# A two-layer hybrid decoder step: loads of the first stage, rows, states, variance sums and the last scalings in another order

## What was changed

Weight tile 0 waits for no piece of x any more; tile 1 waits for quarter 1 of block 0 and tile 3 for quarter 1 of block 1, where tiles 0 and 3 waited for quarter 2 of these blocks. The squares and rows of the last quarter of block 2 stand ahead of the gate and sigmoid of pair 2, block 0. On SyncE's queue the states of convolution 0 and of the short convolution stand ahead of the copies of pair 0, and those of convolutions 1 and 2 ahead of the copies of pairs 2 and 4. The variance products run behind block 1 of `triple(l, 2)` instead of block 0, and the normed rows follow one block later. In the last stage the scalings of finished blocks come at other steps, the last block's output goes to a buffer of its own in contiguous form, its rows from 11 on take gain and root in one VectorE operation, the last four gates use exp, log and exp in place of sigmoid, the small log that stood behind the last gate is gone, and `yT` no longer holds the 64 columns ahead.

```diff
-END_ROWS = ((0, 4), (4, 4), (8, 4), (12, 2), (14, 2))
-END_AT = {38: (1, 0, 4), 39: (1, 4, 4), 40: (1, 8, 4), 41: (1, 12, 4), 45: (2, 0, 4), 46: (2, 4, 4)}
+END_AT = {39: (1, 0, 4), 40: (1, 4, 4), 41: (1, 8, 4), 42: (1, 12, 4), 45: (2, 0, 4), 46: (2, 4, 2), 47: (2, 6, 2)}
+END_LAST = ((8, 4), (12, 4))
+UNSCALED = 11
+LAST_ROWS = ((0, 4), (4, 4), (8, 3), (11, 3), (14, 2))
+YCUTS = (0, CUT1 - HALO, CUT2 - HALO, W - HALO)
...
+        def finished(k, nk, b):
+            lo, hi = fb(L - 1, b)
+            if b != LAST[2]:
+                return hv(h_t, k, nk, lo, hi)
+            w = hi - lo
+            return CT[L - 1].rearrange("p k w -> p (k w)").bitcast(F32)[:, k * w:(k + nk) * w].rearrange("p (k w) -> p k w", k=nk)
...
             def variances(l, b):
-                if b == 0:
+                if b == 1:
                     for c in range(3):
                         channels(l, "var", c)
...
-                        if n and t == (3 if l < L - 1 else 2):
+                        if n and t == (3 if l < L - 1 else 1):
                             ones(l, "e", bs[n - 1], s, 0, width(*fb(l, bs[n - 1])))
...                                                   # ScalarE, last stage
                     square(l, "e", m, b, lo, hi)
+                    if last and b == LAST[2] and m >= UNSCALED:
+                        return
...
-                    e.activation(out=t, in_=t, func=AF.Sigmoid).then_inc(*a_gate.up(l, "ple", m, b))
-                    if last and n == len(order) - 1:
-                        a.wait_ge(*v_set.at("ones"))
-                        e.activation(out=scr_t[:], in_=ones_t[:, 0:1], func=AF.Ln).then_inc(*a_warm.up())
+                    if last and n >= 44:
+                        e.activation(out=t, in_=t, func=AF.Exp, scale=-1.0).then_inc(*a_gate.up(l, "exp", m, b))
+                        a.wait_ge(*a_gate.at(l, "exp", m, b))
+                        e.activation(out=t, in_=t, func=AF.Ln, bias=1.0).then_inc(*a_gate.up(l, "log", m, b))
+                        a.wait_ge(*a_gate.at(l, "log", m, b))
+                        e.activation(out=t, in_=t, func=AF.Exp, scale=-1.0).then_inc(*a_gate.up(l, "ple", m, b))
+                    else:
+                        e.activation(out=t, in_=t, func=AF.Sigmoid).then_inc(*a_gate.up(l, "ple", m, b))
...                                                   # ScalarE, first stage
-                    for q in range(3):
+                    for q in range(4):
                         squares(2, q)
                     sigmoid(0, 2, 0)
-                    squares(2, 3)
...
-                triple(l, 2, lambda b: normed(l, b))
-                triple(l, 3)
+                triple(l, 2, lambda b: normed(l, b - 1) if b else None)
+                triple(l, 3, lambda b: normed(l, 2) if b == 0 else None)
...                                                   # VectorE, last stage
+                if b == LAST[2] and k >= UNSCALED:
+                    for r in range(k, k + nk):
+                        v.wait_ge(*v_emb.at(L - 1, "h", r, b))
+                        e.scalar_tensor_tensor(out=finished(r, 1, b)[:, 0, :], in0=h1(r, lo, hi), scalar=cs("nfin", r), in1=rstd_t[:, lo:hi],
+                                               op0=ALU.mult, op1=ALU.mult).then_inc(*v_norm.up(*((k, b) if r == k + nk - 1 else ("row", r, b))))
+                    return
...
+                    if l == L - 1 and n == 45:
+                        final(*END_AT[n])
                     if n:
                         rest(n - 1)
-                    if l == L - 1 and n in END_AT:
+                    if l == L - 1 and n in END_AT and n != 45:
                         final(*END_AT[n])
...                                                   # VectorE, first stage
-                    for q in range(3):
+                    for q in range(4):
                         first_rows(2, q)
-                    gate(0, 2, 0)
-                    mix(0, 2, 0)
-                    first_rows(2, 3)
-                    gate(0, 2, 1)
-                    mix(0, 2, 1)
+                    for b in range(2):
+                        gate(0, 2, b)
+                        mix(0, 2, b)
...                                                   # GpSimd, loads of weights
-                if i in (0, 3):
-                    g.wait_ge(*s_hx[2 if i == 0 else 6].at())
+                if i in (1, 3):
+                    g.wait_ge(*s_hx[1 if i == 1 else 5].at())
...                                                   # SyncE
-                send(l, 0)
                 if l == 0:
+                    conv_state(l, 0)
+                    short_state(l)
+                    send(l, 0)
                     send(l, 1)
-                conv_state(l, 0)
-                short_state(l)
-                if l == 0:
+                    conv_state(l, 1)
                     send(l, 2)
-                for j in range(1 if l else 3, 6):
+                    send(l, 3)
+                    conv_state(l, 2)
+                else:
+                    send(l, 0)
+                    conv_state(l, 0)
+                    short_state(l)
+                for j in range(1 if l else 4, 6):
```

More of the change, by code:

```diff
@@ L193 @@
     banks: object
-SEMS = ["filled", "a_sq", "a_rstd", "a_gate", "a_row", "a_conv", "a_ln", "a_cat", "a_sc", "a_tap", "a_fin", "a_warm",
+SEMS = ["filled", "a_sq", "a_rstd", "a_gate", "a_row", "a_conv", "a_ln", "a_cat", "a_sc", "a_tap", "a_fin",
         "v_set", "v_row", "v_bank", "v_gate", "v_diag", "v_conv", "v_ln", "v_cat", "v_sc", "v_pool", "v_res", "v_hist", "v_tap", "v_act",
@@ L221, in build_program @@
     ple_proj = dt_in("ple_proj", [L * 256, D])
-    yT = dt_out("yT", [128, KC * W])
+    yT = dt_out("yT", [128, KC * (W - HALO)])
     ns_out = dt_out("nst", [L, 128, NNS])
@@ L239, in build_program @@
         onesf_t = sb("onesf", [128, 128])
-        scr_t = sb("scr", [128, 1])
         ns_t = sb("ns", [128, NNS])
@@ L244, in build_program @@
         signals = {n: Signal(n, es.enter_context(nc.semaphore(n)), known.seen[n] if known else None) for n in SEMS}
-        (filled, a_sq, a_rstd, a_gate, a_row, a_conv, a_ln, a_cat, a_sc, a_tap, a_fin, a_warm,
+        (filled, a_sq, a_rstd, a_gate, a_row, a_conv, a_ln, a_cat, a_sc, a_tap, a_fin,
          v_set, v_row, v_bank, v_gate, v_diag, v_conv, v_ln, v_cat, v_sc, v_pool, v_res, v_hist, v_tap, v_act,
          v_emb, v_norm, g_sum,
-         s_gain, s_cst, s_hist, s_hp0, s_hp1, s_hs, s_hf, s_fo0, s_fo1, s_ns, s_old, s_wpl, s_ptb, s_ptw, s_y0, s_y1) = [signals[n] for n in SEMS[:45]]
+         s_gain, s_cst, s_hist, s_hp0, s_hp1, s_hs, s_hf, s_fo0, s_fo1, s_ns, s_old, s_wpl, s_ptb, s_ptw, s_y0, s_y1) = [signals[n] for n in SEMS[:44]]
         s_rep = [signals[f"s_rep{i}"] for i in range(4)]
@@ L376, in root_at, with y_out @@
             return {0: {39: [0], 45: [1]}, 1: {38: [1], 44: [2]}}[l].get(n, [])
+        def finished(k, nk, b):
[4 more added lines that the diff above has]
+            return CT[L - 1].rearrange("p k w -> p (k w)").bitcast(F32)[:, k * w:(k + nk) * w].rearrange("p (k w) -> p k w", k=nk)
+        def y_out(k, nk, b):
+            w = YCUTS[b + 1] - YCUTS[b]
+            o = KC * YCUTS[b] + k * w
+            return yT[:, o:o + nk * w].rearrange("p (k w) -> p k w", k=nk)
         def rstd_x(l, b):
@@ L912, in embed @@
                 if last:
[L913 to L918, removed]
+                    b = LAST[2]
+                    root(l, "e", b, *fb(l, b))
+                    for k, nk in LAST_ROWS[1::2]:
+                        a.wait_ge(*v_norm.at(k, b))
+                        e.dma_start(out=y_out(k, nk, b), in_=finished(k, nk, b)).then_inc(*s_y[1].up(k, by=16))
             for l in range(L):
@@ L1237, in final @@
                 v.wait_ge(*a_rstd.at(L - 1, "e", b))
+                if b == LAST[2] and k >= UNSCALED:
[4 more added lines that the diff above has]
+                    return
                 v.wait_ge(*a_fin.at(k + nk - 1, b))
-                e.tensor_tensor(out=hv(h_t, k, nk, lo, hi), in0=hv(h_t, k, nk, lo, hi), in1=rstd_t[:, lo:hi].unsqueeze(1).broadcast_to([128, nk, hi - lo]),
+                e.tensor_tensor(out=finished(k, nk, b), in0=hv(h_t, k, nk, lo, hi), in1=rstd_t[:, lo:hi].unsqueeze(1).broadcast_to([128, nk, hi - lo]),
                                 op=ALU.mult).then_inc(*v_norm.up(k, b))
@@ L1272, in embed @@
                 if l == L - 1:
-                    final(LAST[1], 8, 4)
-                    final(LAST[1], 12, 4)
-                    for k, nk in END_ROWS:
+                    for k, nk in END_LAST:
+                        final(LAST[1], k, nk)
+                    for k, nk in LAST_ROWS:
                         final(LAST[2], k, nk)
@@ L1512, in final @@
             def final(b, k, nk):
-                lo, hi = fb(L - 1, b)
                 s.wait_ge(*v_norm.at(k, b))
-                e.dma_start(out=hv(yT, k, nk, lo, hi), in_=hv(h_t, k, nk, lo, hi)).then_inc(*s_y[0].up(k, b, by=16))
```

(7 more changed lines are left out.)

## What the kernel has to compute

```python
for i in range(2):                                   # DEPTH
    z = rmsnorm(h, norm_mix) @ w_in                  # 2048 -> 4352
    y_a = pool_mixer(u_a)                            # 512 channels, windows 2, 4, 8, 16
    g = glu_a * sigmoid(glu_b)                       # 768 channels
    cb = layernorm(causal_dwconv(g, 31 taps) + bias) # mean and variance over 768
    y_b = silu(cb) @ conf_pw + conf_pw_b
    y_c = sc_b * causal_dwconv(sc_c * sc_h, 3 taps)  # 768 channels
    h = h + concat(y_a, y_b, y_c) @ w_out
    up = rmsnorm(h, norm_ffn) @ w_up                 # 2048 -> 11264
    upc = causal_dwconv(up, 3 taps)
    h = h + (silu(upc[:5632]) * upc[5632:]) @ w_down
    gate = sigmoid(rmsnorm(h, norm_ple) @ ple_gate)
    h = h + (p[i] @ ple_proj) * gate
y = rmsnorm(h, norm_final)                           # and the last rows of each state
```

## The kernel as it stood

| what | before |
|---|---|
| timed runs, median (lowest to highest) | 3040.4 us (3038.2 to 3385.04) |
| the profiled execution's own time | 3038.68 us |
| its span, slowest core | 3037.1 us |
| spans of the eight cores | 3032.6 to 3037.1 us |
| mean granted TensorE clock | 0.997 on every core |
| TensorE matmul (PE) busy | 2987.7 us, 98% |
| VectorE (DVE) busy | 1779.4 us, 59% |
| ScalarE (ACT) busy | 864.5 us, 28% |
| GpSimd (POOL) busy | 529.0 us, 17% |
| chain that ended last, shares | PE 94%, DMA 3%, DVE 1%, issue 1% |
| DMA share, 0 to 15, 15 to 25, 25 to 48, 48 to 64 us | 0.75, 0.86, 0.90, 0.71 |
| DMA share and rate, 3025 to 3031 us | 1.01, 382 GB/s |

### Profiler output for the unedited kernel

One profiled execution on the slowest core, in us unless ns is written; L12 is line 12 of the kernel. 1 busy time (PEld: TensorE's weight loads), 2 busy tenths in 40 slices (PEclk: granted clock), 3 DMA queues, 4 the chain that ended last, 5 costly groups with the idle time before them and its releaser, 6 DMA issues.

```text
span 3037.1 us, 57466 instructions; the slowest of 8 cores (3032.6 to 3037.1 us)
## 1 busy us (share of the span) xinstructions
PE 2987.7 (98%) x20747; PEld 1944.2 (64%) x20747; DVE 1779.4 (59%) x3719; ACT 864.5 (28%) x1692; POOL 529.0 (17%) x751
## 2 busy tenths in 40 slices
PE   6999999999999999999999999999999999999997
PEld 4666666666666666666666666666666666666664
DVE  3575447556565656656545752665656565665656
ACT  4132223212121213316541412231213131331465
POOL 0230240100000000015322303301000000001531
PEclk9999999999999999999999999999999999999998
DMA  7734735544444444443355347356454444444443
GB/s 186 177 63 83 112 64 87 96 76 74 75 75 75 76 75 79 71 74 68 57 108 127 67 89 118 60 84 104 72 86 75 82 77 79 70 80 78 70 70 127
DMA packets 122565, 263.19 MB, mean 87 GB/s; under 512 B 36272, under 2 KB 64432, under 8 KB 122288
## 3 DMA queue, kind: packets, MB, share of 16 engines
q0 software_dynamic: 74112, 213.48, 42.7%
q1 hardware_dynamic: 42768, 38.51, 4.6%
q10 hardware_dynamic: 5408, 7.54, 0.8%
HBM read 449.11 MB, written 15.97 MB: 153 GB/s over the span
## 4 chain that ended last, share of the span: by engine, by line
PE 94%; DMA 3%; DVE 1%; issue 1%; ACT 0%; POOL 0%; DVEq 0%; SPq 0%; ACTq 0%; POOLq 0%
PE ps L409 85%; PE ps L607 7%; PE ps L513 1%; DMA h<-xT 1%; DMA wb<-w_up 1%; DMA wb<-w_in 1%; DVE h L1239 0%; DVE U L1070 0%; DMA xb<-U 0%; ACT U L789 0%; PE ps L440 0%; DVE U L1253 0%; PE ps L433 0%; DVE xb L1086 0%; ACT L731 0%
## 5 line engine op out<-in xcount | busy, mean ns | idle before, releaser
L409 PE MATMUL ps<-xa,wb 128*128 128x364 bf16 (+6 forms) x8736 | 1335.8, 315 | 24.6 <-DMA wb<-w_in 21.2
L409 PE MATMUL ps<-xb,wb 128*128 128x364 bf16 (+6 forms) x8736 | 1311.3, 312 | 2.2 <-DMA wb<-w_up 2.0
L409 PEld LDWEIGHTS ps<-xa,wb 128*128 128x128 bf16 x8736 | 853.7, 98 | 494.9 <-issue 32.5
L409 PEld LDWEIGHTS ps<-xb,wb 128*128 128x128 bf16 x8736 | 852.6, 98 | 449.8 <-issue 5.4
L1188 DVE SCALAR_TENSOR_TENSOR U<-ps,cstt,U 128x364 f32<-128x364 f32 (+3 forms) x1056 | 610.4, 578 | 226.4 <-ACT U L853 137.7
L853 ACT ACTIVATE U<-ps,cstt 128x364 f32<-128x364 f32 (+2 forms) x528 | 292.5, 554 | 1262.1 <-PE ps L409 1262.1
L1141 DVE TENSOR_TENSOR h<-ps,h 128x364 f32<-128x364 f32 (+4 forms) x672 | 349.4, 523 | 418.5 <-PE ps L409 269.9
L1354 POOL DMA_DIRECT2D wb<-w_up x176 | 93.6, 532 | 1045.0 <-PE ps L409 1045.0
L1423 POOL TENSOR_TENSOR U<-U 128x364 f32<-128x364 f32 (+4 forms) x231 | 198.4, 863 | 269.5 <-ACT U L835 245.6
L835 ACT ACTIVATE U<-h 128x364 bf16<-128x364 f32 (+4 forms) x270 | 133.6, 495 | 255.2 <-DVE h L1141 202.3
L1181 DVE COPY ps<-ps 128x2 f32<-128x2 f32 x296 | 49.9, 169 | 224.3 <-ACT U L853 224.1
(11 more groups left out here) (130 smaller groups left out, 1442.9 us busy)
## 6 DMA issues: line engine op xcount, KB each, us to landing
wb<-w_up POOLq DMA_DIRECT2D x176, 512.0 KB, 6.3
wb<-w_in POOLq DMA_DIRECT2D x68, 512.0 KB, 6.9
wb<-w_down POOLq DMA_DIRECT2D x64, 448.0 KB, 5.9
wb<-w_out POOLq DMA_DIRECT2D x32, 512.0 KB, 6.1
wb<-w_down POOLq DMA_DIRECT2D x32, 512.0 KB, 5.4
wb<-ple_gate POOLq DMA_DIRECT2D x32, 512.0 KB, 5.3
h<-xT SPq DMA_DIRECT2D x8, 728.0 KB, 9.0
yT<-h SPq DMA_DIRECT2D x8, 728.0 KB, 3.4
```

The costliest lines, as they stand in the source:

```text
L409: ins = e.matmul(out, lhsT=lhs(k), rhs=rhs(k), start=first and k == ks[0], stop=key is not None and k == ks[-1])
```

## Expected

TensorE, busy 98% of the span, was taken as the bound, so only start, waits and tail could give time: 6 + 2 + 3 = 11 us off about 3039.5 us, predicting 3028.5 us, range 3021 to 3036.

## Measured

New time over old: 0.9976, so close to no change.

The kernel after takes 3032.76 us (median of 15 runs, 3031.29 to 3644.84), before 3039.83 us (15 runs, 3036.38 to 3647.98). The ratio is 0.9976, interval 0.9968 to 0.9985: 7.3 us faster (0.0024 x 3039.83), between 4.6 and 9.7. Medians and extremes here, and the medians in the quoted expectations, count every execution; the ratio, and all times and spans of the experiments, leave out executions in which the cores of a die ran at a lower clock. The profiled execution took 3034.55 us.

What follows compares the result with a forecast made beforehand.

Steps and rivals of the forecast that it cites:

- The start: Up to the last block of x: 4 us less before TensorE's first product, as much for that block; together about 6 us.
- The row order: First stage, last block of x: its rows no longer stand behind a gate on VectorE, removing most of 2.6 us of waits.
- The middle: Layer norm: later variance products give ScalarE's squares one more block of TensorE's work; most of 2.4 us of waits goes.
- The tail: After TensorE's last product: about 2 us from filling VectorE's 2.61 us gap before a sigmoid's result, 1 to 2 us in final writes.
- The three functions in place of one: Last stage's gates: three functions replacing one sigmoid were to take back some of the tail's gain; no size given.
- The other side: Start: weights slow x's first block, copies behind a state load delay convolutions, some 6 us against a smaller gain; 3044 us.

## Looking back

### Why the prediction was right in direction and range, and one and a half times too large

The forecast was 3028.5 us, 11 us faster, within 3021 to 3036; measured is 3032.76, 7.3 us faster. The main cause of the gain is waits removed far from the loads: with the variance products and normed rows put back the mean span of the cores grew by 2.9 us, with the last stage put back by 2.0 us, where the whole change took 6.2 us off. The whole first stage put back cost 1.9 us (standard error 0.5), and the earlier loads by themselves 0.3 us. The three parts add up to 6.8 us, which their errors allow.

**The start: forecast 6 us, measured 1.9. This step failed.** The forecast took about 4 us off the wait ahead of the first product and "as much" off the last block of x, for which TensorE was to wait in any case. The first product did come 6.3 us sooner (13.79 against 20.05 on the mean of the cores). But the lead did not reach the blocks behind it: the rows of block 1 were done at 37.81 us after and at 37.83 us before, those of the last block at 58.08 instead of 60.80, 2.7 us. The first weight tile now moves while the first block of x does, and slows it: the rows of quarter 1 were ready at 15.40 us instead of 11.95. Weight tile 1 waits for that quarter, so it was asked for at 14.45 us, later than the 13.55 us at which all three tiles were asked for before, though its gate is one quarter earlier. The gate was named by a piece of x, and the piece itself had moved. VectorE's rows on the cores of the two traces' slowest executions show it. Before, core 3 (quarter 1 of block 0 and the last quarter of block 1):

```profile
11.16 1.39 DVE L968 TENSOR_SCALAR xa<-h,cstt 128x376 bf16<-128x376 f32 x4 [1.75 <-DMA h<-xT]
...
37.51 1.40 DVE L968 TENSOR_SCALAR xa<-h,cstt 128x364 bf16<-128x364 f32 x4 [0.37 <-DMA h<-xT]
```

After, core 5:

```profile
14.25 1.47 DVE L987 TENSOR_SCALAR xa<-h,cstt 128x376 bf16<-128x376 f32 x4 [3.59 <-DMA h<-xT]
...
37.90 1.36 DVE L987 TENSOR_SCALAR xa<-h,cstt 128x364 bf16<-128x364 f32 x4 [1.48 <-DMA h<-xT]
```

Asking for block 1 sooner as well brought its rows 1.95 us forward and cost 3.1 us of span: TensorE then waited for weight tiles, and on seven of eight cores its granted clock fell to 0.50 behind such a wait. Little of the DMA engines' time was idle: their share from 15 to 37 us was 0.89 before (core 3) and 0.94 after (core 5). The forecast had read that share, and still took 4 us out of it. The Trainium skill ("DMA: Bandwidth & Descriptors", Issuing engines are not separate DMA queues) says that transfers issued from different engines run on the same 16 DMA engines and interleave; the 3.5 us that quarter 1 lost to one weight tile agree.

The row order was to take off most of 2.6 us of waits. On the mean of the cores these waits were only 1.5 us before, and they are 3.85 us after, moved to blocks 0 and 1. Nor did TensorE wait for the last block of x on every core: before, four cores (0, 3, 5 and 6) stood still for 2.29 us ahead of its last quarter, while VectorE made a gate that stood ahead of these rows, and the other four for 0.6 us or less. On core 3:

```profile
63.47 4.91 PE L409 MATMUL ps<-xa,wb 128*128 128x364 bf16 x20 [2.29 <-DVE xa L968]
```

After, one core waits there, 0.9 us. This is where the stage gained: between the sums over channels of blocks 1 and 2 TensorE took 24.4 us before and 22.6 after on the mean of the cores, which is 1.9 of the 2.1 us by which the second of them comes sooner. With the rows alone put back the span was 0.5 us shorter, and two cores waited there, 0.3 and 1.3 us; with the loads alone put back three cores did, 0.8 to 1.2 us; with loads, rows and states back together the 2.29 us returned on two cores. So loads and rows can stand in for each other at that wait. That this makes the 1.9 us of span is argued, not shown: no kernel put back loads and rows without the states.

**The middle: forecast about 2 us, right.** The waits of 1.0 and 1.4 us for ScalarE's squares went to none, and came back as 2.4 us, 2.9 us of span, when the variances were put back.

**The tail: forecast 3 us, measured 2.0 by the runs, 2.05 in the traces, by a partly other way.** The forecast named the 2.61 us in which VectorE stood idle before a sigmoid's result. Nearly half of that idle time was a table load: ScalarE changed from sigmoid to log for one block's root, back to sigmoid, and to log again, 1.28 us each. Before, core 3:

```profile
3010.20 1.28 ACT L731 ACT_TABLE_LOAD   x1
...
3012.58 1.28 ACT L905 ACT_TABLE_LOAD   x1
...
3021.02 1.28 ACT L908 ACT_TABLE_LOAD   x1
```

With the last four gates made of exp, log and exp, the loads of 3012.58 and 3021.02 are gone, and the last root comes 6.6 us behind the last embedding product instead of 9.2. The three functions in place of one, which were to take some back, are what removes the loads. How much of the 2.6 us the loads are is not shown: the scalings that moved and the five rows that ScalarE no longer scales are in it too, and no run put back one without the others. VectorE gives back 1.35 us: it needs 7.54 us from the start of that root's exp to its own end, 6.19 before, with five single rows of 0.48 us and a block that it hasn't finished when the root comes. The writes behind it take 5.3 us instead of 6.1; these 0.8 us are just under the 1 to 2 us forecast. Ahead of all this the last stage takes 129.5 us from its first embedding product to its last in place of 129.2, so 0.3 us of the 2.05 is lost again. The Trainium skill ("ScalarE: Activation LUTs", Table sets: the hidden batching unit) has log and exp in one set; the trace agrees, with no load among the four gates. The Trainium skill ("ScalarE: Activation LUTs", What ACT_TABLE_LOAD costs) puts a change at about 1.28 us of load and 1.38 us of drain. The load is 1.28 us here too; of the drain the trace shows nothing, the activations ahead and behind it following within 0.03 us (3010.19, load 3010.20, next 3011.49).

**The other side.** The forecast's case for a slower kernel had the weights slow the first block of x, and they did: its rows were done at 19.93 us instead of 16.49. Copies held behind a state load were to keep the convolutions waiting. From the third to the fourth convolution TensorE does need 0.4 us more (15.07 against 14.68), and from the second to the third 1.1 us less. At the end neither is left: with the old order of states alone put back the span was 0.2 us longer.

### What to carry to other kernels

A load that is asked for sooner can win no more than the DMA engines' idle time in that stretch, here a tenth of it; look at when the rows behind it are done, not at when the first product starts. A gate that is tied to another transfer moves with that transfer, so recompute when it opens. At the end of a kernel, look in ScalarE's timeline for table loads between functions that alternate: there they are short enough to hide in a list of groups and long enough to stop two engines.

### What the runs showed that was not expected

TensorE's first products are slow, for longer where waits stand in between. Before (core 3), the first 16 products of 376 columns took 4.87 us from start to start of the next group (304 ns each) and the next 16 took 2.55 (159 ns). After (core 5), with waits between groups of four, the 16 products with ones behind them still took 3.73 us (233 ns each). On the mean of the cores the first product to the first of these products with ones takes 7.49 us, waits included, in place of 4.60. The granted clock of both stretches reads 1.00, but the trace's record of the clock only begins where the products become fast, at 25.9 us before and 24.1 us after; so that column says nothing of the first products. Later it does: before, core 3 stood still for 2.29 us ahead of 63.47 us, and in the view of stretches (PE, PEld, DVE, ACT, POOL busy with counts, granted clock, DMA share, GB/s) the clock falls to 0.50, the lower of the two levels of 1.2 and 2.4 GHz; over the 6 us the mean is 0.76:

```profile
64.00:66.00 2.00, 2.00 (x8) 1.05 (x7) 0.74 (x2) 0.36 (x1) 0.53 (x1) 0.50 0.00 0
64.00:70.00 6.00, 6.00 (x31) 3.44 (x30) 0.74 (x2) 0.36 (x1) 1.06 (x2) 0.76 0.49 87
```

After, core 5, without that wait:

```profile
64.00:70.00 6.00, 6.00 (x41) 3.81 (x39) 0.98 (x2) 2.70 (x4) 0.53 (x1) 1.00 0.95 158
```

Ten products more fit into the same 6 us. Core 0 shows the same fall; cores 5 and 6, which stood still as long, do not.

The second surprise is that a lead at 125 us need not last: with the state order put back TensorE is 1.5 us behind there and level at the end.
